# Order of work in the chunk steps and at both ends of the last stage of a hybrid decoder layer

### What does this kernel compute?

```python
z = rmsnorm(x) @ w_in            # q, k, v, o-gate, i-gate, f-gate (4 heads of 128), B, C, u (512 channels)
# for each chunk, with C the state (and n beside it as one more column):
num = scores @ v + decay * (q @ C)
h   = num / max(|den|, exp(-m))
C   = cdec * C + (w * k)^T @ v
# after the chunks:
hm  = rmsnorm_per_head(h) * sigmoid(o)
yc  = B * causal_conv3(C_gate * u)
x  += concat(hm, yc) @ w_out
x  += relu(rmsnorm(x) @ w_up)^2 @ w_down
x  += sigmoid(rmsnorm(x) @ w_ple_gate) * (p @ w_ple_proj)
y   = rmsnorm(x) * norm_final
```

### What does the change do?

In each chunk step, on TensorE, ScalarE, VectorE and GpSimd alike, the keys' product, the state addition, its copy and its decay move ahead of the first dense share; on TensorE the second dense share moves from before the numerator's product to behind it, and on ScalarE behind the numerator's copy and squares. In the last stage GpSimd serves row tile 0 (`rs_rows(2, 0)`) before it scales `wpp`; the sum of block 4's squares (`total(2)`) moves from GpSimd to VectorE, between block 4's residual and row tile 0; and for the last two row tiles the squares, the inverse root and the final norm of the tile before stand behind the gate, multiplication and addition of the tile that follows.

```diff
--- before.py
+++ after.py
@@ -466,7 +466,6 @@
                 tb = BLOCK_OF[i]
                 if i + 1 < NT:
                     scores(i + 1)
-                dense(i, 0)
                 bank('pair', DVE, 'kv', i)
                 pe.wait_ge(*DVE.at('out', 'kT', i))
                 pe.wait_ge(*ACT.at('out', 'v', i))
@@ -474,7 +473,7 @@
                 for h in range(4):
                     inst = pe.matmul(pair()[:, h // 2, h % 2, :], kw[i % 2][:, h, :], vb(i)[:, h, 0:129], start=True, stop=True)
                 inst.then_inc(*PE.up('kv', i))
-                dense(i, 1)
+                dense(i, 0)
                 bank('pair', ACT, 'num', i)
                 pe.wait_ge(*DVE.at('out', 'S', i))
                 if i > 0:
@@ -486,6 +485,7 @@
                     if i > 0:
                         inst = pe.matmul(o, qb(tb)[:, h, loc(i)], Cb[i % 2][:, h, 0:129], start=False, stop=True)
                 inst.then_inc(*PE.up('num', i))
+                dense(i, 1)
                 dense(i, 2)
                 if i > 0:
                     back(i - 1)
@@ -532,7 +532,7 @@
                 inst.then_inc(*PE.up('tr', j, t))
 
             def ones4(j):
-                ones('all', j, 4, nacc, (POOL if j < 3 else DVE).at('ss', j, 4))
+                ones('all', j, 4, nacc, (POOL if j < 2 else DVE).at('ss', j, 4))
 
             def up(fb, tb):
                 for fc in range(4):
@@ -812,9 +812,9 @@
             def square4(j, fo):
 
                 if fo >= 2:
-                    act.wait_ge(*(POOL if j < 3 else DVE).at('sqfree', j, fo - 2))
+                    act.wait_ge(*(POOL if j < 2 else DVE).at('sqfree', j, fo - 2))
                 elif j > 1:
-                    act.wait_ge(*POOL.at('sqfree', j - 1, fo + 6))
+                    act.wait_ge(*(POOL if j < 3 else DVE).at('sqfree', j - 1, fo + 6))
                 act.wait_ge(*(DVE.at('x', j, 4, fo) if j < 3 else POOL.at('x', 3, 4, fo)))
                 act.activation(out=sqb[fo % 2], in_=xb(4)[:, fo, :], func=AF.Square).then_inc(*ACT.up('sq', j, 4, fo))
 
@@ -898,7 +898,7 @@
             for fo in range(8):
                 square4(2, fo)
             for s in range(NR + 3):
-                if s >= 3:
+                if 3 <= s < NR + 1:
                     square_rows(3, s - 3)
                 if 1 <= s < NR + 1:
                     moved(2, s - 1)
@@ -909,6 +909,8 @@
                 if 2 <= s < NR + 2:
                     gate(512, 'gr', s - 2, 0)
                     gate(512, 'gr', s - 2, 1)
+                if s >= NR + 1:
+                    square_rows(3, s - 3)
                 if s == 4:
                     for fo in range(8):
                         gate(144, 'pg', 4, fo)
@@ -1067,7 +1069,6 @@
             for i in range(NT):
                 if i + 1 < NT:
                     weigh(i + 1)
-                dense(DENSE[3 * i])
                 dve.wait_ge(*PE.at('kv', i))
                 kv = pair()
                 Cv = Cst[:, :, 0:129].rearrange("p (a b) v -> p a b v", a=2)
@@ -1078,6 +1079,7 @@
                     dve.wait_ge(*ACT.at('Cb', i))
                     dve.tensor_tensor(out=Cv, in0=ctmp[:, :, 0:129].rearrange("p (a b) v -> p a b v", a=2), in1=kv, op=ALU.add).then_inc(*DVE.up('out', 'kv', i))
                 DVE.table['dve', ('Cst', i)] = DVE.n
+                dense(DENSE[3 * i])
                 if i > 0:
                     scaled(i - 1)
                 dense(DENSE[3 * i + 1])
@@ -1240,17 +1242,17 @@
                                          op0=ALU.add, op1=ALU.mult).then_inc(*DVE.up('out', *key))
                 DVE.table['dve', ('u', i)] = DVE.n
 
-            def total3():
+            def total(j):
                 for fo in range(1, 8):
-                    dve.wait_ge(*ACT.at('sq', 3, 4, fo))
+                    dve.wait_ge(*ACT.at('sq', j, 4, fo))
                     if fo == 1:
-                        dve.wait_ge(*PE.at('ones', 2, 4))
-                        dve.tensor_tensor(out=nacc, in0=sqb[0], in1=sqb[1], op=ALU.add).then_inc(*DVE.up('ss', 3, 4))
-                        DVE.table['dve', ('sqfree', 3, 0)] = DVE.n
+                        dve.wait_ge(*PE.at('ones', j - 1, 4))
+                        dve.tensor_tensor(out=nacc, in0=sqb[0], in1=sqb[1], op=ALU.add).then_inc(*DVE.up('ss', j, 4))
+                        DVE.table['dve', ('sqfree', j, 0)] = DVE.n
                     else:
                         dve.wait_ge(*DVE.now())
-                        dve.tensor_tensor(out=nacc, in0=nacc, in1=sqb[fo % 2], op=ALU.add).then_inc(*DVE.up('ss', 3, 4))
-                    DVE.table['dve', ('sqfree', 3, fo)] = DVE.n
+                        dve.tensor_tensor(out=nacc, in0=nacc, in1=sqb[fo % 2], op=ALU.add).then_inc(*DVE.up('ss', j, 4))
+                    DVE.table['dve', ('sqfree', j, fo)] = DVE.n
 
             def final_rows(t):
                 if t == 0:
@@ -1260,10 +1262,11 @@
 
             dve.wait_ge(*k['out_s'].at('n'))
             downs(7, 4)
+            total(2)
             for s in range(NR + 3):
                 if s < NR:
                     resid_rows(2, s, 'dr', 7)
-                if s >= 3:
+                if 3 <= s < NR + 1:
                     final_rows(s - 3)
                 if 2 <= s < NR + 2:
                     gated_ple(512, ('gr', s - 2, 0), ('pr', s - 2, 0))
@@ -1271,13 +1274,15 @@
                     normed_rows(2, s)
                 if 2 <= s < NR + 2:
                     gated_ple(512, ('gr', s - 2, 1), ('pr', s - 2, 1))
+                if s >= NR + 1:
+                    final_rows(s - 3)
                 if s == 2:
                     normed(2, 4, range(8), rst)
                 if s == 4:
                     for fo in range(8):
                         gated_ple(144, ('pg', 4, fo), ('pp', 4, fo))
                 if s == 5:
-                    total3()
+                    total(3)
                 if s == 8:
                     normed(3, 4, range(8), rst)
 
@@ -1346,11 +1351,11 @@
                     pool.wait_ge(*PE.at('S', j))
                     pool.wait_ge(*k['dbc%d' % (j % 2)].at('d', j))
                     pool.tensor_tensor(out=qb(tb)[:, :, loc(j)], in0=qb(tb)[:, :, loc(j)], in1=dbc[j % 2], op=ALU.mult).then_inc(*POOL.up('qd', j))
-                gates(i, 0)
                 if i + 1 < NT:
                     pool.wait_ge(*DVE.at('Cst', i))
                     pool.tensor_tensor(out=ctmp[:, :, 0:129], in0=Cst[:, :, 0:129], in1=cdec_bc[:, i + 1, :].unsqueeze(2).broadcast_to([128, 4, 129]),
                                        op=ALU.mult).then_inc(*POOL.up('ctmp', i + 1))
+                gates(i, 0)
                 gates(i, 1)
                 if i + 2 < NT:
                     decay(i + 2)
@@ -1434,9 +1439,9 @@
             pool.dma_start(out=pTb.rearrange("p k n -> p (k n)"), in_=pT_d).then_inc(*k['pT'].up('w'))
             pool.wait_ge(*PE.at('up', 7, 3, UP7[-1]))
             pool.dma_start(out=wpp.rearrange("p k n -> p (k n)"), in_=w_pp).then_inc(*k['wpp'].up('w'))
+            rs_rows(2, 0)
             pool.wait_ge(*k['wpp'].at('w'))
             pool.tensor_scalar(out=wpp, in0=wpp, scalar1=0.5, scalar2=None, op0=ALU.mult).then_inc(*POOL.up('wpp'))
-            total(2)
 
             nu = [0]
 
@@ -1448,15 +1453,17 @@
                 POOL.table['pool', ('xa', i)] = POOL.n
 
             for s in range(NR + 3):
-                if s >= 3:
+                if 3 <= s < NR + 1:
                     rs_rows(3, s - 3)
-                if s < NR:
+                if 0 < s < NR:
                     rs_rows(2, s)
                 if 2 <= s < NR + 2:
                     for half in range(2):
                         if half == 0:
                             pool.wait_ge(*DVE.at('xn', 2, s - 2))
                         added(xr(s - 2)[:, half * 512:half * 512 + 512], 512, 'xr', 3, s - 2, half)
+                if s >= NR + 1:
+                    rs_rows(3, s - 3)
                 if s == 4:
                     pool.wait_ge(*DVE.at('h', 2, 4, 7))
                     for fo in range(8):
```

### Where does the old version spend its time?

One profiled execution on the slowest core, in us unless ns is written; L12 is line 12 of the kernel. 1 busy time (PEld: TensorE's weight loads), 2 busy tenths in 40 slices (PEclk: granted clock), 3 DMA queues, 4 the chain that ended last, 5 costly groups with the idle time before them and its releaser, 6 DMA issues.

```text
span 962.3 us, 16106 instructions; the slowest of 8 cores (946.9 to 962.3 us)
## 1 busy us (share of the span) xinstructions
PE 843.0 (88%) x5000; PEld 439.6 (46%) x5081; DVE 567.1 (59%) x980; ACT 325.0 (34%) x707; POOL 228.4 (24%) x274
## 2 busy tenths in 40 slices
PE   0697999877776889999899999999999995999993
PEld 0343445543443444545454545445454553454441
DVE  3464234667767567675556657556665632656763
ACT  2433136533424356522111211112121131456552
POOL 1000028744443121211020200202000004355563
PEclk9889999998999999999999999999999998899997
DMA  7750144416154571131241330515036041011211
GB/s 184 189 146 17 33 82 106 114 45 165 46 131 111 144 178 45 45 87 46 44 88 44 77 100 22 111 44 133 22 68 130 1 89 44 22 46 66 81 69 73
DMA packets 18867, 79.15 MB, mean 82 GB/s; under 512 B 2770, under 2 KB 3538, under 8 KB 14562
## 3 DMA queue, kind: packets, MB, share of 16 engines
q0 software_dynamic: 4464, 29.91, 17.0%
q1 hardware_dynamic: 14322, 48.21, 15.3%
HBM read 94.97 MB, written 13.08 MB: 112 GB/s over the span
## 4 chain that ended last, share of the span: by engine, by line
PE 72%; DVE 11%; issue 6%; DMA 5%; ACT 3%; POOL 2%; DVEq 1%; ACTq 0%; POOLq 0%; SPq 0%
PE psum L334 69%; DVE arena L933 2%; DMA arena<-w_in 2%; DMA arena<-xT 1%; DMA arena<-sC 1%; PE psum L531 1%; DVE arena L1029 1%; DVE arena L1030 1%; ACT arena L767 1%; DMA arena<-w_pp 1%; DVE arena L1142 1%; DVE arena L1024 1%; ACT arena L830 1%; DVE arena L1047 1%; DVE arena L1239 0%
## 5 line engine op out<-in xcount | busy, mean ns | idle before, releaser
L334 PE MATMUL psum<-arena 128*128 128x512 bf16 (+4 forms) x4347 | 808.0, 343 | 58.0 <-DVE arena L933 19.1
L334 PEld LDWEIGHTS psum<-arena 128*128 128x128 bf16 (+1 forms) x4428 | 398.2, 100 | 436.6 <-issue 86.2
L855 ACT ACTIVATE arena<-psum 128x512 f32<-128x512 f32 (+2 forms) x160 | 82.0, 515 | 297.0 <-PE psum L334 283.7
L1130 DVE TENSOR_TENSOR arena<-arena,psum 128x512 f32<-128x512 f32 x240 | 160.1, 684 | 36.9 <-PE psum L334 36.8
L1167 DVE TENSOR_TENSOR arena<-arena,psum 128x512 bf16<-128x512 f32 (+2 forms) x160 | 92.3, 583 | 132.5 <-ACT arena L855 130.6
L1377 POOL DMA_DIRECT2D arena<-w_down x8 | 4.4, 546 | 284.1 <-DVE arena L1122 153.0
L830 ACT ACTIVATE arena<-arena 128x1024 bf16<-128x1024 f32 x45 | 47.3, 1051 | 56.9 <-POOL arena L1447 48.1
L1142 DVE SCALAR_TENSOR_TENSOR arena<-arena 128x1024 bf16<-128x1024 f32 x30 | 40.7, 1356 | 19.6 <-POOL arena L1396 15.5
L1447 POOL TENSOR_TENSOR arena<-arena 128x512 f32<-128x512 f32 (+1 forms) x38 | 47.1, 1261 | 15.4 <-DVE arena L1239 15.3
L933 DVE SCALAR_TENSOR_TENSOR arena<-arena 128x512 bf16<-128x512 f32 (+3 forms) x64 | 31.9, 569 | 24.4 <-ACT arena L659 24.4
L841 ACT ACTIVATE arena<-psum 128x1024 bf16<-128x1024 bf16 x30 | 30.4, 1016 | 32.5 <-PE psum L531 32.5
(11 more groups left out here) (190 smaller groups left out, 571.2 us busy)
## 6 DMA issues: line engine op xcount, KB each, us to landing
arena<-w_up POOLq DMA_DIRECT2D x8, 1024.0 KB, 10.2
arena<-w_down POOLq DMA_DIRECT2D x8, 1024.0 KB, 9.1
arena<-sC SPq DMA_DIRECT2D x16, 512.0 KB, 4.1
yT<-arena SPq DMA_DIRECT2D x15, 512.0 KB, 2.6
arena<-xT SPq DMA_DIRECT2D x6, 1024.0 KB, 7.8
arena<-xR SPq DMA_DIRECT2D x3, 2048.0 KB, 9.3
arena<-gscr SPq DMA_DIRECT2D x16, 256.0 KB, 3.4
sCo<-arena SPq DMA_DIRECT2D x8, 512.0 KB, 2.7
```

The costliest lines, as they stand in the source:

```text
L334: inst = pe.matmul(out, l, r, start=(i == 0), stop=(i == len(pairs) - 1))
L855: act.activation(out=rtmp[i % 2][:, 0:n], in_=Pf(banks.of('up', fb, fc, tb))[:, 0:n], func=AF.Relu).then_inc(*ACT.up('relu', i))
L1130: dve.tensor_tensor(out=xr(t)[:, hs], in0=xr(t)[:, hs], in1=Pf(banks.of(*key, t, half)), op=ALU.add).then_inc(*DVE.up('out', *key, t, half))
```

### How fast was the old version?

| | before |
|---|---|
| median of 3 runs | 961.94 us (961.85 to 962.33) |
| the profiled execution's own time | 963.96 us |
| its span, slowest core (0) | 962.3 us |
| spans of the eight cores | 946.9 to 962.3 us |
| TensorE matmul busy | 843.0 us (88%) |
| VectorE busy | 567.1 us (59%) |
| ScalarE busy | 325.0 us (34%) |
| GpSimd busy | 228.4 us (24%) |
| 200 to 250 us: TensorE and VectorE busy, granted clock | 39.25 and 36.04 us, 0.92 |
| 250 to 300 us: the same | 35.30 and 36.15 us, 0.93 |
| 800 to 820 us: the same | 9.27 and 4.46 us, 0.82 |
| 840 to 930 us: the same | 86.67 and 58.62 us, 1.00 |
| 950 us to the end: the same | 0.00 and 3.76 us, 0.60 |

### Faster or slower?

The kernel needs nearly the same time, 0.31% more.

The changed kernel took 967.85 us against 964.08 us before, medians of 20 runs each. A few runs of most kernels were disturbed on the cores of one die; ratios here leave them out. The ratio is 1.0031, 95% interval 1.0017 to 1.0045: slower by about 3 us. The prediction was 941 us.

The account below looks back on a forecast made before the run. The prediction took both changed stages, the chunk steps and the last stage, to be bounded by TensorE waiting. Its sum was 961.9 - 10 (chunk steps) - 7 (last stage's first tile) - 4 (its end) = 941 us, range 928 to 954.

Parts of the forecast that it names:

- That the numerator waits for VectorE's addition: Chunk steps: the numerator's product waits on pair banks that VectorE's state addition must free, 24.0 us in nine waits.
- Shorter waits, not none: about 10 us of the 24 come back: Sixteen chunk steps: with the addition moved earlier, the numerator's waits shrink, saving about 10 of 24 us, higher clock included.
- The higher clock that fewer gaps would bring: Chunk steps: fewer TensorE gaps would raise its clock; counted within the about 10 us saved, no size of its own.
- "7 us" at its first tile: Last stage's first tile: GpSimd serving it before scaling w_pp puts the transpose near 809; second tile delayed 2 us; net 7.
- "4 us" at its end: End of last stage: without the detour through tile 13's final norm, the last norm starts near 953, not 957.23: 4 us.
- The other side: Chunk steps: addition ends behind previous step's convolution, two more us lost in each of 15 steps, about 971 us; slower: 0.04.

### Why was the prediction wrong?

**The main cause.** The kernel became 0.31% slower (3 us) because the chunk stage lost 10.2 us, of which the last stage gave back 8.1. The chunk stage lost because TensorE's wait ahead of the numerator's product grew from 27.9 to 40.3 us (mean of 8 cores). Keys' and numerator's product share two PSUM banks, and TensorE must wait until VectorE's addition has freed them. The change moved the second dense share's matmuls from ahead of the numerator to behind it, so in steps 3 and 6 TensorE is ready for the numerator 2.6 us after the head of the step (the next chunk's scores product), where it had been ready after 5.9 us (step 3, without convolution work) and 4.3 us (step 6, with it); the addition, which stayed behind VectorE's weighing of the next step's scores and keys (two instructions of 0.68 us) and, in step 6, behind the previous step's convolution, ended no sooner in these steps (5.43 and 5.44 us after the head in step 6, 3.99 and 3.98 us in step 3). This was shown from both sides: with only that share put back ahead of the numerator, on TensorE and ScalarE, the wait fell to 22.0 us and the kernel took 945 us (0.9823 of before); with only the addition put ahead of the weighings the wait fell to 21.7 us and it took 947.5 us (0.9842). With the share put back the chunk stage was 8.1 us shorter than before (186.7 against 194.8 us), near the 10 us forecast: the early keys' product and addition are a gain, and the moved share turned it into a loss.

**That the numerator waits for VectorE's addition** was right. In all 27 waits, before and after, TensorE started 0.46 to 0.61 us after the addition's end, also where the profile names ScalarE or GpSimd. The forecast counted 24.0 us in nine waits from the two largest rows; there were 28.8 us in twelve.

**"Shorter waits, not none: about 10 us of the 24 come back"** is the step that failed: the term of -10 us in the sum measured +10.2 us. The prediction named both facts that decide it, that only the first share is left as cover and that the two weighings stand ahead of the addition, and did not set them against each other. In a step without convolution (step 3), from the keys' product on, the first share lasted until 176.91 where the product had begun at 174.78: 2.1 us of cover, where before the two products had 3.7 us between them (171.96 to 175.65) and no wait. Against it stood, from the same product, ScalarE's exponential with the copies ahead of it (until 176.26), two weighings, the addition and 0.47 us of reaction: 4.0 us. So three steps that had not waited now waited 1.9 to 3.3 us, 7.4 of the 12.7 us. The rows had shown only the steps that waited; what moved cover does to the steps that do not wait was never asked. In convolution steps the saving was real where the addition had stood behind three convolution instructions of its own step: it ended 2.3 to 2.6 us sooner after the head of steps 5, 8, 11 and 14, and 0.5 to 1.0 us of that was left once the cover was gone. Where the convolution tile of the step before held VectorE (steps 6, 9 and 12) the addition ended no sooner; in step 6 TensorE was ready 1.7 us sooner and waited 1.6 us longer.

**"The higher clock that fewer gaps would bring"** did not come, as the gaps grew: on the slowest core the granted clock over the chunk stage was 0.95 before and 0.93 after. The chunk stage of before (core 0), the columns being the window, its length, the busy us of TensorE's matmuls, its weight loads, VectorE, ScalarE and GpSimd, then the clock and two columns on DMA:

```profile
141.70:337.90 196.20, 155.99 (x1062) 87.99 (x1079) 131.26 (x274) 84.11 (x251) 93.79 (x101) 0.95 0.43 108
```

and of after (core 3):

```profile
138.30:346.90 208.60, 161.82 (x1079) 89.26 (x1079) 124.74 (x274) 84.59 (x251) 94.61 (x101) 0.93 0.42 101
```

With the second share back ahead of the numerator the chunk stage's clock was 0.95 again. VectorE's, ScalarE's and GpSimd's busy times did not grow by more than 1 us, so the stage did not become longer through more work. TensorE's busy time, for the same matmuls, grew by 2.1 us in the mean of the eight cores (156.5 to 158.6 us), with the mean clock at 0.95 and 0.94 (the 5.8 us between the two rows above are partly 17 matmul records that are missing from before's); the other 8.1 us of the stage's 10.2 are idle time of TensorE. (The wait ahead of the numerator grew by more than that, 12.4 us, because waits of the dense groups shrank.)

**The last stage: "7 us" at its first tile and "4 us" at its end** was right in kind and 3 us short: the stage gained 8.1 us of 11, and the last stage's changes alone made the kernel 8.4 us faster (ratio 0.9913). At the first tile the forecast was a transpose 9 us sooner (near 809 where it had been 818.14), less 2 us for the second tile. Counted from the last relu, the norm that this transpose needs began 8.5 us sooner (20.0 us after it before, 11.5 us now), but it took 4.56 us instead of 1.28 while GpSimd scaled w_pp beside it; so the transpose came 16.2 us after the last relu (825.99 against 809.8) where it had been 21.4, and TensorE's idle time there fell by 5.3 us, from 10.68 to 5.43. The 2 us that the second tile was to lose did not come: GpSimd had done with the scaling at 826.49 and then waited 2.8 us for ScalarE's squares of the second tile, whose transpose ran at 831.83 without a listed wait. The end gained 3.1 us (18.3 to 15.2 from the last gate group on), not 4. No run took the changes at the first tile and at the end apart.

**The other side.** The prediction's own counter was that the addition, now sooner needed, would end behind the previous step's convolution in every step and cost 2 us in each of 15, for 971 us. In direction this is what happened: the wait appeared in all 15 steps. By its sum (941 + 30) the chunk steps would have ended 20 us above before's; they ended 10.2 us above. Its condition held in the steps 6, 9 and 12, which lost 1.6 to 1.9 us each, but not in steps 1 to 3, which have no convolution and lost 1.9 to 3.3 us each, nor in steps 5, 8, 11 and 14, which gained. At a chance of 0.04 for a slower kernel it was far underrated.

### What carries over to other kernels?

When two products share a buffer, TensorE's independent work ahead of the second one is cover for whoever must free the buffer, and moving it away can cost in every step, also in those that show no wait. Before such a move, write down for one step of each kind two times from the head of the step: when TensorE will be ready for the buffer, and when the chain on the other engines frees it, the reaction time included; list the steps without a wait too. Starting the first product sooner gained nothing in the steps in which the engine that frees the buffer was still at earlier work (5.43 us before and 5.44 us after). And an instruction that frees something another engine needs should stand at the head of its in-order queue: here putting it ahead of two weighings was worth as much as the cover (21.7 and 22.0 us of wait left).

### What did the runs show of the hardware?

The norm of the first row tile (128x1024, two operands in SBUF) took 4.56 us while GpSimd's scaling of 128x2048 bf16 ran (821.11 to 826.49), against a median of 1.28 us for its line. It began 0.18 us after the scaling. The longest instruction of this line took 4.56 us on all eight cores in every kernel that has the last stage's changes; in the kernel before and in the one with the chunk steps' changes alone, where GpSimd scales earlier, the longest on any core took 3.02 us, and the first row tile's norm, with GpSimd idle, 1.28 us (816.71 in before).

The Trainium skill, "SBUF — State Buffer", section "Who interferes with whom", says that such an instruction of VectorE contends with a GpSimd instruction that reads SBUF, and its section "SBUF: two separate sides" that whichever starts first keeps the shared pair for the whole instruction. The direction agrees with the row. But the norm ended at 825.85, 0.64 us before the scaling's recorded end; a block up to that end, and 1.28 us of work behind it, would have ended near 827.8, though GpSimd's spans in this profile are rough. No run moved the scaling alone, so that it is the cause of the 4.56 us is likely but not shown.

From the end of VectorE's addition to the first matmul that waited for it passed 0.46 to 0.61 us in the 27 waits of the kernels before and after, mostly 0.46 or 0.47 us; that belongs in the sum for such a chain. ScalarE's copy and GpSimd's decay, which waited for the same addition in step 3, both started 0.15 us after its end (178.47 against 178.32).
